# Dividing the attention values on ScalarE, and a new order of work at both borders of attention

**Profiler page.** One profiled execution on the slowest core, in us unless ns is written; L12 is line 12 of the kernel. 1 busy time (PEld: TensorE's weight loads), 2 busy tenths in 40 slices (PEclk: granted clock), 3 DMA queues, 4 the chain that ended last, 5 costly groups with the idle time before them and its releaser, 6 DMA issues.

```text
span 818.0 us, 14457 instructions; the slowest of 8 cores (804.1 to 818.0 us)
## 1 busy us (share of the span) xinstructions
PE 735.6 (90%) x4347; PEld 364.9 (45%) x4347; DVE 400.4 (49%) x1011; ACT 274.9 (34%) x612; POOL 425.9 (52%) x485
## 2 busy tenths in 40 slices
PE   1575989989999997899799999999999999999993
PEld 0232444445444444454335555454554455544441
DVE  0334879978999898242111113122232121266777
ACT  0235446545565553333111211211111122153342
POOL 8121555767677768763634344431333433356675
PEclk9889999999999999999989999999999999999997
DMA  9998767577676749623595065400065300011113
GB/s 142 170 216 165 148 142 164 124 145 153 140 193 131 149 110 188 104 28 64 38 156 103 2 71 69 68 0 1 5 74 78 52 1 1 1 52 59 79 78 154
DMA packets 125499, 78.08 MB, mean 95 GB/s; under 512 B 84976, under 2 KB 113776, under 8 KB 125424
## 3 DMA queue, kind: packets, MB, share of 16 engines
q1 hardware_dynamic: 95568, 51.31, 27.6%
q0 software_dynamic: 29856, 25.86, 22.5%
HBM read 71.50 MB, written 9.47 MB: 99 GB/s over the span
## 4 chain that ended last, share of the span: by engine, by line
PE 62%; DMA 10%; DVE 7%; issue 7%; SPq 6%; POOL 4%; ACT 2%; DVEq 0%; POOLq 0%; ACTq 0%
PE pb L734 25%; PE pb L765 23%; PE pb L446 8%; DMA WA<-w_in 6%; PE pb L641 4%; DMA PTall<-Pall 2%; DMA x1T<-x1bf 2%; DVE yacc L1328 2%; SPq L1778 1%; SPq L1807 1%; DVE yacc L1362 1%; DVE ylst L1334 1%; DMA swaT<-o_sb 1%; SPq L1815 1%; POOL yacc L1528 1%
## 5 line engine op out<-in xcount | busy, mean ns | idle before, releaser
L1681 POOL TENSOR_TENSOR hT<-hr 128x384 bf16<-128x384 bf16 (+2 forms) x160 | 140.3, 880 | 232.8 <-ACT hr L960 232.1
L446 PE MATMUL pb<-WA,xT 128*128 128x512 bf16 (+3 forms) x816 | 187.3, 379 | 36.9 <-DMA WA<-w_in 26.2
L734 PE MATMUL pb<-x1T,WA 128*128 128x384 bf16 (+2 forms) x1120 | 207.9, 346 | 13.6 <-ACT hr L960 12.1
L960 ACT ACTIVATE hr<-pb 128x384 bf16<-128x384 f32 (+2 forms) x160 | 82.3, 516 | 295.6 <-PE pb L734 283.4
L1328 DVE TENSOR_TENSOR yacc<-yacc,pb 128x512 f32<-128x512 f32 x96 | 65.8, 685 | 199.0 <-PE pb L765 199.0
L734 PEld LDWEIGHTS pb<-x1T,WA 128*128 128x128 bf16 x1120 | 110.0, 99 | 109.2 <-issue 26.3
L446 PEld LDWEIGHTS pb<-WA,xT 128*128 128x128 bf16 (+1 forms) x816 | 78.6, 102 | 119.7 <-issue 55.8
L765 PE MATMUL pb<-WB,hT 128*128 128x512 bf16 x512 | 112.1, 379 | 0.1
L765 PE MATMUL pb<-WA,hT 128*128 128x512 bf16 x512 | 112.1, 379 | 0.0
L765 PEld LDWEIGHTS pb<-WB,hT 128*128 128x128 bf16 x512 | 50.0, 98 | 60.1 <-issue 0.9
L765 PEld LDWEIGHTS pb<-WA,hT 128*128 128x128 bf16 x512 | 50.1, 98 | 59.7
(11 more groups left out here) (155 smaller groups left out, 746.0 us busy)
## 6 DMA issues: line engine op xcount, KB each, us to landing
yacc<-xpt SPq DMA_DIRECT2D x16, 512.0 KB, 4.0
yacc<-xp SPq DMA_DIRECT2D x16, 512.0 KB, 5.1
y_p<-yacc SPq DMA_DIRECT2D x15, 512.0 KB, 2.6
WA<-w_up POOLq DMA_DIRECT2D x14, 512.0 KB, 8.2
WA<-w_in POOLq DMA_DIRECT2D x5, 1024.0 KB, 32.7
WA<-w_down POOLq DMA_DIRECT2D x8, 512.0 KB, 7.3
WB<-w_down POOLq DMA_DIRECT2D x8, 512.0 KB, 5.3
yacc<-w_out POOLq DMA_DIRECT2D x2, 1024.0 KB, 44.1
```

What stands on the lines that cost most here:

```text
L446: ins = pe.matmul(PB[bank_of(s, name)][0:R, 0:c1 - c0], lhsT=xT[s % 2][:, kc, 0:R], rhs=w_in_sb(name)[:, kc, :], start=(kc == 0), stop=(kc ...
L734: ins = pe.matmul(PB[up_bank(fc)][:, 0:ncol], lhsT=wup(bi, fc // 2)[:, kc, fc % 2 * 128:fc % 2 * 128 + 128], rhs=x1T[b][:, kc, :], start=( ...
L960: act.activation(hr[n % 2][:, 0:ncol], PB[up_bank(fc)][:, 0:ncol], AF.Relu).then_inc(a_hr, 1)
L1681: TT(hT[u % 2][:, fc, 0:ncol], hr[n % 2][:, 0:ncol], hr[n % 2][:, 0:ncol], op=ALU.mult).then_inc(g_hT, 1)
```

**Timings so far.**

- time, median of 3: 818.82 us (817.07 to 840.59)
- profiled execution: time, span: 820.18 us, 818.0 us
- busy TensorE, VectorE: 735.6 us (90%), 400.4 us (49%)
- busy ScalarE, GpSimd: 274.9 us (34%), 425.9 us (52%)
- 61 to 102 us: TensorE, VectorE, ScalarE, GpSimd busy: 31.3, 28.3, 18.7, 15.0 of 41 us
- 102 to 286 us: TensorE busy: 172.0 of 184 us, granted clock 0.91 to 1.00
- 184 to 204 us: TensorE, VectorE, ScalarE, GpSimd busy: 20.0, 18.0, 11.5, 15.3 of 20 us
- 306 to 347 us: TensorE busy: 33.3 of 41 us, granted clock 0.93 and 0.91

**Computes.**

```python
def sink_softmax(s, sinks):                      # one learned sink logit per head in the denominator
    snk = jnp.broadcast_to(sinks.astype(jnp.float32).reshape(SWA_KV_HEADS, SWA_REP, 1, 1), s.shape[:-1] + (1,))
    p = jax.nn.softmax(jnp.concatenate([s, snk], axis=-1), axis=-1)
    return p[..., :-1]

p = in_proj(x)                                   # rq, rk, rv, rg (512 each), sq 512, sk 128, sv 128
o_ret = retention(rope(rq), rope(rk), rv)        # 4 heads, a state of 128 x 128 carried from chunk to chunk
mix_ret = silu(rg) * group_norm(o_ret) * gn_w
mix_swa = sink_softmax(rope(sq) @ rope(sk).T / 8, sinks) @ sv     # 8 query heads, 2 kv heads, 3 chunks of 64 keys
x = layer_norm(ALPHA * x + concat(mix_ret, mix_swa) @ w_out) * ln1_w + ln1_b
h = square(relu(x @ w_up))                       # 4096 columns
y = layer_norm(ALPHA * x + h @ w_down) * ln2_w + ln2_b
```

**Patch.**

- The division of the attention values moves from VectorE (two multiplications with a broadcast operand) to ScalarE (eight activations of 64 columns with a scale per row), between the exponentials of the two halves of a step. VectorE keeps the denominators and their reciprocals.
- On ScalarE the norm's scaling and the cast of the next input tile move behind the second exponentials, and the gate's tanh ahead of the decay of the values.
- On GpSimd the sample heads of step 1 move to the end of the step, the norm weight moves behind the second rotary sum, and the norm bias of the last step moves behind the squares of MLP units 0 and 1.
- At the end of attention TensorE transposes the values of tile NS-3 itself (with a copy by VectorE) where a DMA did so, its output projection is split in two around the last retention scores, and the wait for the last state moves from the first to the second block of MLP unit 0. Some casts for the MLP come in another order.

```diff
-        TR = {"sq0": 1, "sq1": 2, "qk0": 3, "qk1": 4, "sq16": 5, "P15a": 6, "P15b": 7, "qk16": 8, "P0": 9, "P1": 10, "o15": 11,
-              "mix": 12, "o16": 13}
+        TR = {"sq0": 1, "sq1": 2, "qk0": 3, "qk1": 4, "sq16": 5, "P15a": 6, "P15b": 7,
+              "qk16": 8, "o14": 9, "P0": 10, "P1": 11, "o15": 12, "mix": 13, "o16": 14}
...
+        O_BANK = {NS - 3: 2, NS - 2: B_SWA[0], NS - 1: B_SWA[1]}
@@ tensor_program: ret_outputs, swa_values and out_proj wait for a_pvn where they waited for v_pvn
-            def out_proj(s):
+            def out_proj(s, halves=(0, 1)):
...
-                elif s >= NS - 2:
+                elif s >= NS - 3:
                     pe.wait_ge(v_tr, TR["o%d" % s])
...
             def o_last(s):
-                pe.wait_ge(v_pvn, s + 1)
-                pe.wait_ge(v_tr, TR["P0"] if s == NS - 2 else TR["mix"])
-                transposes(B_SWA[0] if s == NS - 2 else B_SWA[1], o_sb, 128, 4)
+                pe.wait_ge(a_pvn, s + 1)
+                pe.wait_ge(v_tr, TR[{NS - 3: "P15b", NS - 2: "P0", NS - 1: "mix"}[s]])
+                transposes(O_BANK[s], o_sb, 128, 4)
...
                 if u == 0 and fcs[0] == 0:
                     pe.wait_ge(v_gate, NS)
-                    pe.wait_ge(v_S, n_kv(NS - 1))
+                    pe.wait_ge(v_tr, TR["o14"])
...
+                    if n == 1:
+                        pe.wait_ge(v_S, n_kv(NS - 1))
...
                 if not nxt:
-                    out_proj(NS - 3)
+                    o_last(NS - 3)
+                    out_proj(NS - 3, (0,))
...
                 ret_scores(s)
+                if not nxt:
+                    out_proj(NS - 3, (1,))
@@ scalar_program
+            def values_scale(s):
+                n = 1 if s == 0 else 4
+                act.wait_ge(v_rden, s + 1)
+                if s == 1:
+                    act.wait_ge(d_os, 16)
+                elif s >= NS - 2:
+                    act.wait_ge(p_tr, TR["o%d" % (s - 1)])
+                elif s >= 2:
+                    act.wait_ge(d_ms[(s - 1) % 3], n_ms(s - 1))
+                for f in range(n):
+                    for g in range(2):
+                        ins = act.activation(o_sb[:, f * 128 + g * 64:f * 128 + g * 64 + 64], PB[B_PV[g]][:, f * 65:f * 65 + 64],
+                                             AF.Copy, scale=rden[:, g, f:f + 1])
+                ins.then_inc(a_pvn, 1)
...
                 exps(s, 0)
+                if nxt:
+                    values_scale(s - 1)
+                exps(s, 1)
                 if s >= 3:
                     ln_normalise(s - 3)
                 if s + 2 < NS:
                     x_cast(s + 2)
-                exps(s, 1)
                 if s == 1:
                     scale_w_out(range(0, 2))
                 if nxt:
+                    gate_tanh(s + 1)
                     v_decay(s + 1)
                 if s == 1:
                     scale_w_out(range(2, 4))
-                if nxt:
-                    gate_tanh(s + 1)
                 sink_exp(s)
...
                 if fc == 3:
+                    values_scale(NS - 2)
                     ln_normalise(NS - 3)
...
+                    if u == 1 and fc == 3:
+                        values_scale(NS - 1)
@@ vector_program
-            def values_normalise(s):
+            def denominators(s):
...
                 dve.wait_ge(v_den, s + 1)
+                if s >= 1:
+                    dve.wait_ge(a_pvn, s)
                 dve.reciprocal(rden[:, :, 0:n], den[:, :, 0:n]).then_inc(v_rden, 1)
-                dve.wait_ge(v_rden, s + 1)
-                if s == 1:
-                    dve.wait_ge(d_os, 16)
-                elif s == NS - 1:
-                    dve.wait_ge(p_tr, TR["o15"])
-                elif s >= 2:
-                    dve.wait_ge(d_ms[(s - 1) % 3], n_ms(s - 1))
-                for g in range(2):
-                    ins = TT(o_sb[:, 0:128 * n].rearrange("p (f g d) -> p f g d", g=2, d=64)[:, :, g, :], slots(g)[:, :, 0:64],
-                             rden[:, g, 0:n].unsqueeze(2).broadcast_to([128, n, 64]), op=ALU.mult)
-                ins.then_inc(v_pvn, 1)
...
                     qk_last_copy()
+                    o_copy(NS - 3)
@@ gpsimd_program
                 if s >= 3:
                     ln_rstd(s - 3)
-                if s == 1:
-                    sample_heads()
                 if s == NS - 2:
                     first_weights("sq")
                 if nxt:
                     rope_q(s + 1)
-                if s >= 3 and s != NS - 2:
-                    ln_weight(s - 3)
                 if s == NS - 2:
                     first_weights("skv")
                     first_weights("q")
                 if nxt:
                     rope_k(s + 1)
-                if s == NS - 2:
+                if s >= 3:
                     ln_weight(s - 3)
...
                 gn_rstd(s)
-                if s >= 3:
+                if 3 <= s < NS - 1:
                     ln_bias(s - 3)
                 mix(s)
+                if s == 1:
+                    sample_heads()
             ln_rstd(NS - 3)
...
             ln_weight(NS - 3)
             ln_rstd(NS - 2)
+            ln_bias(NS - 4)
             ln_bias(NS - 3)
@@ sync_program
-                o_transposes(s - 1)
+                if s < NS - 2:
+                    o_transposes(s - 1)
```

More of the change, by code:

```diff
@@ L346, in build_nc @@
             "p_proj", "p_sc", "p_o", "p_kv", "p_ss", "p_pv", "p_op", "p_up", "p_dn", "p_tr"))
-        (a_gcol, a_wo, a_sq, a_V, a_kvf, a_v, a_th, a_Sb, a_ex, a_sexp, a_lnn, a_xb, a_x1bf, a_hr, a_n2, a_lnb, a_lnw, a_sd) = (sem(n) for n in (
+        (a_gcol, a_wo, a_sq, a_V, a_kvf, a_v, a_th, a_Sb, a_ex, a_sexp, a_lnn, a_xb, a_x1bf, a_hr, a_n2, a_lnb, a_lnw, a_sd, a_pvn) = (sem(n) for n in (
             "a_gcol", "a_wo", "a_sq", "a_V", "a_kvf", "a_v", "a_th", "a_Sb", "a_ex", "a_sexp", "a_lnn", "a_xb", "a_x1bf",
-            "a_hr", "a_n2", "a_lnb", "a_lnw", "a_sd"))
-        (v_rq, v_rk, v_sr, v_sq, v_sk, v_skf, v_mx, v_nm, v_den, v_rden, v_pvn, v_tr, v_mask, v_S, v_gst, v_gmv, v_gate, v_gn, v_oadd,
+            "a_hr", "a_n2", "a_lnb", "a_lnw", "a_sd", "a_pvn"))
+        (v_rq, v_rk, v_sr, v_sq, v_sk, v_skf, v_mx, v_nm, v_den, v_rden, v_tr, v_mask, v_S, v_gst, v_gmv, v_gate, v_gn, v_oadd,
          v_lst, v_lmv, v_lst2, v_st2, v_rs, v_nmr, v_w2, v_yadd, v_y) = (sem(n) for n in (
-             "v_rq", "v_rk", "v_sr", "v_sq", "v_sk", "v_skf", "v_mx", "v_nm", "v_den", "v_rden", "v_pvn", "v_tr", "v_mask", "v_S", "v_gst",
+             "v_rq", "v_rk", "v_sr", "v_sq", "v_sk", "v_skf", "v_mx", "v_nm", "v_den", "v_rden", "v_tr", "v_mask", "v_S", "v_gst",
              "v_gmv", "v_gate", "v_gn", "v_oadd", "v_lst", "v_lmv", "v_lst2", "v_st2", "v_rs", "v_nmr", "v_w2", "v_yadd", "v_y"))
@@ L512, in ret_outputs @@
                 elif s >= 1:
-                    pe.wait_ge(v_pvn, s)
+                    pe.wait_ge(a_pvn, s)
                 if s == 0:
@@ L619, in out_proj @@
                     pe.wait_ge(d_ms[p], n_ms(s))
-                for hf in range(2):
+                for hf in halves:
                     if s < NS - 3 and hf == 0:
-                        pe.wait_ge(v_pvn, s + 2)
+                        pe.wait_ge(a_pvn, s + 2)
                     elif s < NS - 3:
@@ L1028, in scalar_program @@
                     relu(u, fc)
-                    if 2 <= u <= 3 and fc < len(BLK[u + 1]):
-                        x1_cast(BLK[u + 1][fc])
+                    if u == 2 and fc in (3, 5):
+                        x1_cast(BLK[3][fc // 2 + 1])
+                    if u == 2 and fc == 7:
+                        x1_cast(BLK[4][0])
+                    if u == 3 and fc in (1, 5):
+                        x1_cast(BLK[4][1 + fc // 4])
+                    if u == 1 and fc == 3:
+                        values_scale(NS - 1)
                     if u == 1 and fc == 7:
@@ L1033, in scalar_program @@
                         ln_normalise(NS - 2)
+                        x1_cast(BLK[2][2])
+                        x1_cast(BLK[3][0])
                         ln_normalise(NS - 1)
-                        x1_cast(BLK[2][2])
+                        x1_cast(BLK[3][1])
                     if u >= 17:
@@ L1211, in o_copy @@
                 dve.wait_ge(p_op, 2 * (s - 2))
-                bank = B_SWA[0] if s == NS - 2 else B_SWA[1]
+                bank = O_BANK[s]
                 dve.tensor_copy(swaT[s % 3][:, :].rearrange("p (r f q) -> p f r q", r=2, f=4),
@@ L1427, in vector_program @@
                 if nxt:
-                    values_normalise(s - 1)
+                    denominators(s - 1)
                 if nxt:
@@ L1446, in vector_program @@
                     qk_last_copy()
+                    o_copy(NS - 3)
                 elif s >= 2:
                     residual(s - 2)
-            values_normalise(NS - 2)
+            denominators(NS - 2)
             P_copy(0)
@@ L1453, in vector_program @@
             mix_copy()
-            values_normalise(NS - 1)
```

(3 more changed lines are left out.)

**Predicted.** TensorE was taken to bound the kernel where the change acts. Gains of 2 us inside attention and 3.5 us at each of two borders sum to 9 us: 818.8 - 9 = 810 us, range 802 to 817 us.

**After the run.** The changed kernel takes 833.61 us (831.48 to 839.86), the kernel before 818.88 us; the ratio is 1.02, with a 95% interval of 1.013 to 1.0269. It is slower by 14.7 us, and the forecast was 9 us faster; whether the loss is over 2% stays open.

A forecast was written before the change was run, and what follows sets the result against it.

The forecast's parts named there:

- TensorE sets the pace: Inside attention, 102 to 286 us: TensorE, busy 172 of 184 us, is the limit and VectorE is not.
- so they should fit: ScalarE inside attention: eight activations fit, given a 3.5 us wait per step and two 2.3 us casts moved behind the second exponentials.
- I give the inside of attention 2 us.: Steps inside attention: a gain of 2 us out of the 12 us in which TensorE rests.
- The price of the division: ScalarE inside attention: eight small activations at 0.3 us each, 2.4 us a step.
- The strongest way to the other side: Inside attention: activations hold second exponentials and transposed probabilities, 1 us in each of 15 steps; borders give nothing; 834 us.
- 3.5 us at the first border.: Start of attention, TensorE's stall until 82.0 us: moving the sample heads to the step's end gains 3.5 of 7 us.
- The 7.0 us stall: First border: TensorE stands still until 82.0 us, as GpSimd's rotary sum comes after sample heads waiting for transposed values.
- 3.5 us at the second border.: From attention to MLP: 3.5 us gained of TensorE's 6.2 us waits for ReLU results, the state and the transposed values.
- the borders: The first and second border, where TensorE waits at the start and end of attention: 3.5 us gained at each.

**Why the prediction was wrong.**

**The main cause.** The forecast was 810 us, the kernel took 833.6 us. The main cause is the new order of work inside attention, which makes other engines' inputs late. With the new borders and everything inside attention as before, the kernel took 808.1 us (0.9917 of before) at 16.2 us a step; the changed kernel takes 17.3 us a step. Two parts are each enough for a loss. With the norm scaling and the input cast behind the second exponentials on ScalarE (and the tanh ahead of the decay of the values), the rest inside as before, it took 830.6 us (1.0172) at 17.9 us a step; the tanh alone left it at 0.9906. With the norm weight behind GpSimd's second rotary sum as the only part it took 820.7 us (1.0077) at 17.1 us a step. The division alone left the step at 16.2 us in its shortest execution, but not the metric: ten executions had a mean of 816.8 us, with the slowest core 8.7 us above the mean core instead of 3.1 us.

**The parts do not add up.** With the division back on VectorE the changed kernel still took 826.9 us (1.0144), with the norm weight put back 830.0 us (1.0174). The step stayed at 17.5 and 17.6 us, held by other waits each time: without the division by the tanh and the slow adds, with the weight put back by the probabilities again. With both put back VectorE was busy 171.5 of 200 us, waited 9.6 us for the tanh and 2.2 us for TensorE (before 176.7, 0.7 and 5.5 us), so its queue had little slack left. The reading that several loops of queues all lie near 16 us and the longest sets the step fits these runs and was not tested further. So what a part costs alone, like the weight, can't be read from undoing that part alone. The division, put back on VectorE, did not change the mean core's time (821.4 and 821.5 us); it brought the slowest core from 11.3 to 3.8 us above the mean core.

**How it reached TensorE.** The changed kernel's sync queue issues the transposes of the divided values ahead of those of the probabilities. It waited 18.0 us for the values in 200 us (7.3 us before) and TensorE 15.8 us for the probabilities (3.7 us before). With the transposes of the window's queries, keys and probabilities issued ahead of those of the values, and all else as changed, that wait was 0.8 us and the kernel took 813.8 us, 0.9976 of before. That one edit takes back 2.2 of the 2.8% that lie between the changed kernel (1.020) and the one with the new borders alone (0.9917), more than putting any single part back. So in the changed kernel most of the loss passes through this place in the queue.

**"TensorE sets the pace", busy 172 of 184 us, so VectorE "is not the limit".** This step failed. In the kernel before, the distance between the value products of two steps was between 15.0 and 19.6 us, with a mean of 16.1 us. So TensorE can do a step in 15.0 us, and 1.1 us of the mean step was already waiting or a lower clock (0.91 to 1.00 in that stretch). The Trainium skill, Perfetto Trace Analysis, opening note on the roofline, says that matmul busy time is a bad metric for the distance to the roofline, because matmuls are pipelined. In this trace the busy row agrees with the shortest step (93% of 16.1 us is about 15 us), so it was not the row that misled, but what was read into it: a busy share near one was taken for proof that the other queues had room. VectorE was busy 160.4 of the same 184 us. They had little, and the steps grew by 1.2 us once entries moved.

**The two casts move behind the second exponentials, "so they should fit".** They fit on ScalarE. The step asked only whether the exponentials would be late, and not what stands behind the casts: the gate's tanh, for which VectorE then waited 10.5 us in 200 us (0.7 us before), and the norm scaling, for which GpSimd's norm weight waits (31.8 us in 200 us on one core, with the weight in its old place). The sum put both at nothing. The division takes part in the late tanh: as the only part it made VectorE wait 5.9 us in 200 us.

**"I give the inside of attention 2 us."** This is the term of the sum that failed: the inside of attention lost 16.1 us in 13 steps. The norm weight behind the sums was not costed inside attention. The price of the division was near: eight activations took 1.75 us, where 2.4 us was estimated, and the exponentials did wait for VectorE alone. But the 0.84 us that left VectorE were given back: its two small rotary adds took 1.54 us a step instead of 0.85 us, since they now met GpSimd's work. With the division as the only part they took 0.51 us, so this comes from the other moves.

**The strongest way to the other side** was put at 834 us by held exponentials, 1 us in each of 15 steps. The time came out so by luck, and the mechanism did not: the exponentials were not held (their waits all end with VectorE's maxima); the transposed probabilities came late by the queue.

**"3.5 us at the first border."** It gave 0.7 us on the mean core. The 7.0 us stall was that of the slowest core; the other seven show 0 to 6.0 us of it, and three of them wait for VectorE's rotary adds instead (3.6 to 3.8 us). After, TensorE waits there for those adds (up to 4.3 us), for the decayed values (0.9 to 2.0 us) and for the input cast (0.7 us). The size itself is loose: in the other kernels with the same first border, the first value product of a full step came at 82.4 to 84.7 us in the mean of the cores, against 85.3 us before.

**"3.5 us at the second border."** With the inside of attention as before, the stretch from the value product 13 steps into the loop to the first down projection gave 0.8 us, and in the changed kernel it lost 2.8 us, as one wait for a ReLU grew to 6.7 us behind the late norm scaling. The gain of the borders came later: from the first down projection to the end 451.3 us fell to 446.0 us, and TensorE's waits for ReLUs behind 380 us, 3.9 to 9.0 us on the eight cores, fell to 1.6 us on each. The new order of the casts for the MLP is a likely reason; it was not run by itself. In sum the borders were right in size, 6.8 us by the ratio 0.9917 against 7 us forecast, and mostly in another place.

**What to carry to other kernels.**

Before a move from one queue to another, list for every engine what stands behind the moved entry in its queue, and who waits for that, not only whether the engine has room. The sync queue is one of those queues: put first what TensorE needs next. If undoing each part alone brings nothing back, add the parts one by one to the version without any, and compare the step length, not the total alone. Where the metric is the slowest core, compare the mean core too: a change can leave the one and move the other.

**What the runs showed of the hardware.**

VectorE's rotary adds of 128 x 64 elements, with both sources in SBUF, took 0.22 us alone and up to 1.13 us beside GpSimd. Timeline of the kernel with division and weight put back, core 3:

```profile
204.97 1.04 POOL L1597 TENSOR_TENSOR mix_tm<-on,grs 128x512 bf16<-128x512 f32 x1
205.01 1.07 DVE L1111 TENSOR_TENSOR sqk_tm<-srA,srB 128x64 bf16<-128x64 f32 x1
```

The add starts 0.04 us behind GpSimd's multiplication of 1.04 us and ends 0.07 us behind it. Moving GpSimd's work in time so costs VectorE 0.7 to 1.0 us a step without a new wait in any list. The Trainium skill, SBUF — State Buffer, section SBUF: two separate sides, says that VectorE with two SBUF inputs and a GpSimd instruction that reads SBUF share a pair of ports, and that who starts first holds it for the whole instruction. The trace agrees, with 1.07 us instead of 0.22 us. So do the others: over the eleven kernels, between 100 and 300 us, 131 of these adds began while GpSimd did nothing, and the longest of them took 0.25 us; every add of over 1.0 us began during a GpSimd instruction.

A wait can cost more than its length. In the changed kernel, on its slowest core, with a granted clock of 0.94 between 173 and 182 us, TensorE stood still for 4.34 us before a value product; the granted clock between 182.4 and 186.6 us was then 0.50, the lower of the two levels (1.2 GHz), and the projection's eight matmuls took 3.60 us instead of 1.90 us:

```profile
182.39 0.84 PE L604 MATMUL pb<-Vr,PTall 64*128 64x65 bf16 x24 [4.34 <-DMA PTall<-Pall]
183.17 3.60 PE L448 MATMUL pb<-WA,xT 128*128 128x512 bf16 x8
...
189.44 1.90 PE L448 MATMUL pb<-WA,xT 128*128 128x512 bf16 x8
```

```profile
182.40:186.60 4.20, 4.20 (x33) 1.91 (x34) 0.88 (x7) 2.74 (x12) 0.00 (x0) 0.50 0.84 201
187.00:197.00 10.00, 10.00 (x58) 4.70 (x57) 8.06 (x23) 5.60 (x13) 5.90 (x8) 0.96 0.55 137
```

The two rows above are the changed kernel's busy times by stretch: TensorE, weight loads, VectorE, ScalarE, GpSimd, then the granted clock. The stall of 4.34 us cost about 1.7 us more behind it, and the busy row counts those as work. Such stretches are a likely reason why single cores of the changed kernel lie so far above the mean; that was not worked out for all of them.
